# Last normalization with tokens on partitions, in two halves

## The diff under test

Step 7 goes on all three engines. `x` is transposed before it is normalized, with tokens on partitions afterwards: channels 0 to 511 (tiles 0 to 3) go into `M` between the products of `pg` 2 and `ple` 2, channels 512 to 1023 into `pj` after `ple` 3. ScalarE squares each transposed half with a sum over the row; the first half's sums become a bias for Ln (with epsilon), the second half's are added in Ln, and Exp gives the root per token. VectorE copies out with the root as a scalar per partition and the weights `g_final_2` as a tile `gfb`, which a new transfer broadcasts to all partitions ahead of the gate weights.

```diff
--- before.py
+++ after.py
@@ -322,6 +322,7 @@
         pt_hi = at("pt_hi", 96, [P, 2, T], F32R)
         pt_lo = at("pt_lo", 100, [P, 2, T], F32R)
         otok = at("otok", 64, [P, 4, D])
+        gfb = at("gfb", 168, [P, D])
 
         off = [201.0]
 
@@ -643,11 +644,12 @@
                 further_blocks(sp, nov, block_in)
 
                 sp.wait_ge(s("experts_done"), 1)
+                sp.dma_start(gfb[:, :], I["g_final_2"].partition_broadcast(P)).then_inc(s("wr_in"), 16)
                 for n in range(n_moe, len(units)):
                     load_unit(n)
             if moe:
                 for t in range(TT):
-                    sp.wait_ge(s("otok_odd" if t % 2 else "otok_even"), t // 2 + 1)
+                    sp.wait_ge(s("otok_odd" if t % 2 else "otok_even"), 2 * (t // 2) + 2)
                     sp.dma_start(out[0, P * t:P * t + P, :], otok[:, t, :]).then_inc(s("out_done"), 16)
                 sp.wait_ge(s("out_done"), 16 * TT)
             else:
@@ -1270,6 +1272,13 @@
                         act.wait_ge(*read_out(g - 1))
                     act.wait_ge(*done)
                     V.send(A(sg[:, :, :], banks, ACT.Sigmoid), free)
+                    if j == 2:
+                        act.wait_ge(s("o_turned"), 1)
+                        V.settle()
+                        for t in range(TT):
+                            V.send(A(y[:, t, :], M[:, t, :], ACT.Square, accum_out=bna[:, t, 0:1]), s("sq_ready"))
+                    elif j == 3:
+                        ln_table()
                 if g in step_after:
                     step(step_after[g])
                     if step_after[g] == 5 and moe:
@@ -1280,10 +1289,12 @@
                         continue
                 advance(g + 2)
             if moe:
-                step(7)
-                for t in range(1, TT, 2):
-                    act.wait_ge(s("o_turned"), t + 1)
-                    V.send(A(otok[:, t, :], pj[:, 2:4, :].rearrange("p a b -> p (a b)"), ACT.Copy), s("otok_odd"))
+                act.wait_ge(s("fin_ready"), 1)
+                for t in range(TT):
+                    act.wait_ge(s("o_turned"), t + 2)
+                    V.link(A(y[:, t, :], pj[:, t, :], ACT.Square, accum_out=bna[:, t, 1:2]))
+                    V.link(A(lbt[:, 0, t:t + 1], bna[:, t, 1:2], ACT.Ln, bias=lbt[:, 1, t:t + 1], scale=1.0 / D))
+                    V.send(A(lbt[:, 0, t:t + 1], lbt[:, 0, t:t + 1], ACT.Exp, scale=-0.5), s("rstd_ready"))
             else:
                 V.settle()
                 V.send(A(stage[:, 0, 0:1], zero[:, :], ACT.Copy), s("test_done"))
@@ -1980,6 +1991,9 @@
                     V.link(TN(tmp[:, :, :], banks, sg[:, :, :], ALU.mult), free)
                     for i in range(2):
                         V.send(TN(x[:, 2 * j + i, :], x[:, 2 * j + i, :], tmp[:, i, :], ALU.add), s("x_new"))
+                    if j == 2:
+                        dve.wait_ge(s("sq_ready"), SQUARED[7] + TT)
+                        V.send(TS(lbt[:, 1, :], bna[:, :, 0], 1.0 / D, EPS, ALU.mult, ALU.add), s("fin_ready"))
                 for c in chunk_after.get(g, ()):
                     if c:
                         V.settle()
@@ -1994,10 +2008,13 @@
                         continue
                 advance(g + 2)
             if moe:
-                step(7)
-                for t in range(0, TT, 2):
-                    dve.wait_ge(s("o_turned"), t + 1)
-                    V.link(v.tensor_copy(otok[:, t, :], pj[:, 0:2, :].rearrange("p a b -> p (a b)")), s("otok_even"))
+                dve.wait_ge(s("wr_in"), 48)
+                for t in range(TT):
+                    dve.wait_ge(s("rstd_ready"), WHOLE[7] + t + 1)
+                    for half, rows in enumerate((M[:, t, :], pj[:, t, :])):
+                        c = slice(T * half, T * half + T)
+                        V.send(STT(otok[:, t, c], rows, lbt[:, 0, t:t + 1], gfb[:, c], ALU.mult, ALU.mult),
+                               s("otok_odd" if t % 2 else "otok_even"))
             if not moe:
                 V.settle(); V.send(v.memset(acc[:, 0, 0:1], 0.0), s("test_done"))
 
@@ -2424,6 +2441,13 @@
                     ssd_ecs(n)
                 elif slot == 2:
                     ssd_yoff(n)
+
+            def turn_half_rows(banks, half, t):
+
+                for i in range(4):
+                    ins = turn(banks[:, t, P * i:P * i + P], x[:, 4 * half + i, P * t:P * t + P], ident[:, :])
+                if half or t == TT - 1:
+                    ins.then_inc(s("o_turned"), 1)
 
             def hook(k, j, slot):
 
@@ -2599,6 +2623,10 @@
                                 hook(G["kind"], G["j"], k // 2)
                 if (G["kind"], G["j"]) == ("hg_i", 1):
                     gm_mix()
+                if (G["kind"], G["j"]) == ("pg", 2):
+                    pe.wait_ge(s("x_new"), 76)
+                    for t in range(TT):
+                        turn_half_rows(M, 0, t)
                 if g in step_after:
                     step(step_after[g])
                     if step_after[g] == 5 and moe:
@@ -2609,15 +2637,9 @@
                     for u in us:
                         ada_sum(u)
             if moe:
-                step(7)
-                pe.wait_ge(s("fin_ready"), 8)
+                pe.wait_ge(s("x_new"), 80)
                 for t in range(TT):
-                    if t >= 2:
-                        pe.wait_ge(s("otok_odd" if t % 2 else "otok_even"), 1)
-                    o = pj[:, 2 * (t % 2):2 * (t % 2) + 2, :].rearrange("p a b -> p (a b)")
-                    for i in range(DT):
-                        ins = turn(o[:, P * i:P * i + P], y[:, i, P * t:P * t + P], ident[:, :])
-                    ins.then_inc(s("o_turned"), 1)
+                    turn_half_rows(pj, 1, t)
 
 
 _INS = ("x", "c", "ada_w", "ada_b", "norm_g", "a_w_in", "a_conv_w", "a_w_out", "m_w_in", "m_conv_w", "m_conv_b",
```

## The computation

```python
def rmsnorm_2(x, g):
    xf = x.astype(jnp.float32)
    y = xf * lax.rsqrt(jnp.mean(xf * xf, axis=-1, keepdims=True) + EPS)
    return y.astype(x.dtype) * g

def second_block(x, p, ...):
    ...
        x = x + hier_moe(h, w_grp[i], w_exp[i], w1[i], w3[i], w2[i])
        h = rmsnorm_2(x, g_ple[i])
        x = x + jax.nn.sigmoid(h @ w_pg[i]) * (p[i] @ w_ple[i])
    return rmsnorm_2(x, g_final)
```

## Where the time went without the edit

| | us |
|---|---|
| median of three runs | 2671.9 |
| the profiled execution's own time | 2677.18 |
| its span | 2675.4 |
| busy: PE, DVE, ACT | 2460.8, 1598.8, 1232.4 |
| last gather of the experts' rows in the chain, 2556.75 to 2566.34 | 9.59 |
| sigmoid of the third gate product starts | 2632.66 |
| sigmoid of the fourth gate product starts | 2647.29 |

### Its profile

The page is one execution under the profiler, slowest core; times in us unless marked ns, Lnnn a source line. Parts: engine busy times, 40 slices in busy tenths (PEclk is TensorE's granted clock), DMA queues, the critical chain, the costliest instruction groups (busy, mean ns, idle before and its releaser), DMA issues.

```text
span 2675.4 us, 30431 instructions
## 1 busy us (share of the span) xinstructions
PE 2460.8 (92%) x11881; PEld 1969.6 (74%) x11896; DVE 1598.8 (60%) x1911; ACT 1232.4 (46%) x1362; POOL 175.2 (7%) x182
## 2 busy tenths in 40 slices
PE   6999999999899999699999999899969899999868
PEld 4888888888777777488888888778656666666646
DVE  5776764655677546453323346433369888888843
ACT  3224322223455545342222244432258888888732
POOL 1001000000000000010000100000013111222010
PEclk8999999999999999799999999999969999999969
DMA  6752655542222221012222232123369999999731
GB/s 246 243 189 79 205 173 173 180 151 64 64 66 77 79 79 64 32 64 95 95 97 92 95 99 79 48 71 102 113 221 391 395 396 397 399 397 400 311 122 55
DMA packets 249083, 447.77 MB, mean 167 GB/s; under 512 B 13936, under 2 KB 214540, under 8 KB 222604
## 3 DMA queue, kind: packets, MB, share of 16 engines
q1 hardware_dynamic: 239356, 414.75, 43.3%
q0 software_dynamic: 5344, 18.09, 2.1%
q10 hardware_dynamic: 4272, 13.37, 1.3%
HBM read 429.40 MB, written 16.78 MB: 167 GB/s over the span
## 4 chain that ended last, share of the span: by engine, by line
PE 70%; DMA 11%; DVE 8%; ACT 6%; issue 4%; ACTq 0%; POOL 0%; SPq 0%; POOLq 0%; DVEq 0%
PE pj L2045 18%; PE pj L2047 17%; PE pj L2046 17%; DMA eraw<-in_w_dram 10%; ACT ew_hi L1004 3%; DVE ew_lo L1683 2%; PE pj L2483 2%; PE pj L2485 1%; PE pj L2484 1%; PE M L2144 1%; PE M L2035 1%; PE M L2475 1%; PE M L2244 1%; ACT w_hi L816 1%; PE M L2245 1%
## 5 line engine op out<-in xcount | busy, mean ns | idle before, releaser
L1338 DVE TENSOR_TENSOR w_lo<-raw,w_hi 128x1024 fp32r<-128x1024 f32 (+1 forms) x300 | 356.1, 1220 | 484.8 <-ACT w_hi L816 484.1
L2045 PE MATMUL pj<-h_hi,w_hi 128*128 128x512 f32 x1488 | 600.9, 404 | 23.5 <-DVE w_lo L1338 16.8
L2046 PE MATMUL pj<-h_lo,w_hi 128*128 128x512 f32 x1488 | 584.5, 393 | 0.0
L2047 PE MATMUL pj<-h_hi,w_lo 128*128 128x512 f32 x1488 | 584.3, 393 | 0.0
L1683 DVE TENSOR_TENSOR ew_lo<-eraw,ew_hi 128x2048 fp32r<-128x2048 f32 x198 | 451.8, 2288 | 73.0 <-ACT ew_hi L1004 70.9
L1004 ACT ACTIVATE ew_hi<-eraw 128x2048 fp32r<-128x2048 f32 x198 | 378.5, 1914 | 67.9 <-PE pj L2253 22.9
L816 ACT ACTIVATE w_hi<-raw 128x1024 fp32r<-128x1024 f32 (+1 forms) x300 | 298.7, 1036 | 176.7 <-PE pj L2047 145.0
L2045 PEld LDWEIGHTS pj<-h_hi,w_hi 128*128 128x128 f32 x1488 | 282.6, 190 | 90.8 <-issue 32.9
L2047 PEld LDWEIGHTS pj<-h_hi,w_lo 128*128 128x128 f32 x1488 | 282.2, 190 | 61.0
L2046 PEld LDWEIGHTS pj<-h_lo,w_hi 128*128 128x128 f32 x1488 | 282.9, 190 | 58.5 <-issue 2.2
L2244 PE MATMUL M<-ew_hi,xgT 128*128 128x512 f32 x528 | 212.5, 403 | 1.9 <-DVE xgT L1688 1.9
(11 more groups left out here) (469 smaller groups left out, 3530.5 us busy)
## 6 DMA issues: line engine op xcount, KB each, us to landing
eraw<-in_w_dram SPq DMA_DIRECT2D x198, 1024.0 KB, 12.0
raw<-in_ada_w_dram SPq DMA_DIRECT2D x48, 1024.0 KB, 5.2
raw<-in_f_w_in_dram SPq DMA_DIRECT2D x44, 1024.0 KB, 5.0
raw<-in_w_in_dram SPq DMA_DIRECT2D x20, 1024.0 KB, 5.1
raw<-in_f_w_out_dram SPq DMA_DIRECT2D x16, 1024.0 KB, 5.2
raw<-in_m_w_in_dram SPq DMA_DIRECT2D x16, 1024.0 KB, 5.3
raw<-in_a_w_in_dram SPq DMA_DIRECT2D x12, 1024.0 KB, 5.1
y_rows<-ytok ACTq DMA_DIRECT2D x33, 256.0 KB, 6.4
```

The costliest lines, as they stand in the source:

```text
L1338: V.send(TN(w_lo[:, q % 4, 0:z - b, :], raw[:, n % 3, b - s0:z - s0, :], w_hi[:, q % 4, 0:z - b, :].bitcast(F32), ALU.subtract), s("lo_rea ...
L2045: mm(o, wh, hi[:, k, :], start=k == 0, stop=False)
L2046: mm(o, wh, lo[:, k, :], start=False, stop=False)
L2047: ins = mm(o, wl, hi[:, k, :], start=False, stop=k == G["nk"] - 1)
```

## Measured

New time over old: 0.9964, so close to no change.

The kernel after takes 2663.34 us (median of 7 runs, 2661.76 to 2666.6), the kernel before beside it 2672.69 us (7 runs, 2671.67 to 2677.38). The ratio is 0.9964, 95% interval 0.9952 to 0.9975: 9.35 us less by the medians, 6.7 to 12.8 us less by the interval. The profiled execution after took 2663.34 us, its span is 2661.6 us; that of before was one of its longer ones, 2677.18 us.

What follows compares the result with a forecast made beforehand. The prediction took a relay of TensorE, ScalarE and VectorE after the third gate product, and a tail without overlap, as the bounds. Terms -11.5 + 4.8 + 0.8 = -5.9 took 2671.9 to 2666.0 us, range 2662.5 to 2670.0.

Steps and rivals of the forecast that it cites:

- The tail: After the last x addition to the end of the span: 22.9 us before, 11.3 forecast, so 11.5 us less.
- transposes and handover: In the tail: four transposes of 0.206 us each and their handover, 1.2 us.
- square, Ln and Exp: In the tail: a square of about 0.65 us, Ln and Exp on one column near 0.2 each, together 1.2.
- eight scalings: In the tail: eight scalings at the old 0.67 us each, 5.5 us with the first one's latency.
- the store: At the end of the tail: the last store as before, 3.4 us.
- The fourth gate product: In the relay after the third gate product: late by 4.5 us, taken as 4.8 because row sums may lengthen squares.
- The 16 transposes between the products: Added in the relay ahead of the fourth gate product: 3.3 us.
- the four squares: On ScalarE in the relay, queued ahead of the weight copy: about 0.55 us each, 2.2 us.
- The strongest case for a slower kernel: Row sum doubles a square (2.6 us in relay, 2.6 in tail), broadcast delays gather 4 us: about 2674.5; slower 0.06.
- the broadcast of 0.5 MB: Weights sent while the experts' rows are gathered: 1.3 us at near 400 GB/s, of which 0.8 was counted.
- The sum: Whole kernel: -11.5 + 4.8 + 0.8 = -5.9 us, so 2671.9 becomes 2666.0.

## Review

### Why the prediction held, and which of its steps did not

The main cause of the gain is the tail after the last addition to `x`: 22.85 us before, 11.07 after. The squares, the column sums by TensorE and the root on 512 columns took 6.4 us of it behind the addition, the scaling pass over all of `x` 5.4 us, 32 transposes 6.6 us, the last copy and the store 4.4. Now the row sums come with the squares, Ln and Exp work on one column (0.29 and 0.20 us by the records), and scaling and copying out are one pass. Against this stand 4.7 us by which the fourth gate product ends later and about 0.6 us lost in the gather. The sum is -11.8 + 4.7 + 0.6 = -6.5 us, and the two profiles, cut at the last row copy of the experts, differ by 6.6.

- The tail was forecast at 11.3 us and took 11.07. Its terms held one by one: transposes and handover 1.2 forecast, 1.28 measured; square, Ln and Exp 1.2 and 1.35; eight scalings 5.5 and 5.35; the store 3.4 and 3.1. The rates had been read from the end of the kernel before, and the work ran under the same conditions: its transposes too ran at half clock (granted clock 0.50 from 2650.5 to 2652.5).
- The fourth gate product was forecast to start 4.8 us late. It started only 3.1 us late and ended 4.69 late, by the distance from the third to the fourth sigmoid. So this step was right only in its total, and that by luck: one term was 1.5 us too large, and a cost of 1.6 us, the clock's, was missing. The 16 transposes between the products were put at 3.3 us, by the 0.206 us of the last ones in the kernel before; they took 1.76 us, 0.11 each. The rate had been read from a stretch at a low clock, as the stretch table of the kernel before shows (start and end, length, busy time of TensorE, its weight loads, VectorE, ScalarE and GpSimd, then the granted clock as a share of 2.4 GHz, the share of the DMA engines and GB/s; 0.50 is 1.2 GHz):

```profile
2640.00:2649.00 9.00, 9.00 (x41) 7.47 (x40) 0.31 (x1) 1.69 (x2) 0.00 (x0) 1.00 0.00 0
...
2664.00:2672.00 8.00, 6.59 (x32) 6.34 (x32) 2.77 (x3) 2.02 (x2) 0.00 (x0) 0.61 0.33 135
```

- That the four squares would hold up ScalarE's weight copies had been foreseen (2.2 us forecast, 2.3 measured). What this does to the clock had not: TensorE stood still for 2.05 us, and its next product ran at half pace from 2632.97 to 2636.36, eight matmuls of about 0.43 us instead of 0.23. The same table after the change:

```profile
2625.00:2630.00 5.00, 5.00 (x32) 4.33 (x30) 0.00 (x0) 3.39 (x10) 0.00 (x0) 1.00 0.01 3
2630.00:2634.00 4.00, 1.95 (x7) 1.32 (x6) 2.83 (x3) 2.47 (x4) 0.00 (x0) 0.86 0.00 0
2634.00:2640.00 6.00, 6.00 (x23) 4.83 (x22) 2.73 (x5) 0.00 (x0) 0.00 (x0) 0.81 0.00 0
```

  The granted clock is 1.00 until 2630 and low in parts of the two stretches behind it.
  With the standstill filled by further transposes and nothing else changed, the distance between the third and the fourth sigmoid fell from 19.32 to 17.69 us; with the weight copies made ahead of the squares it fell to 15.38 us and the clock stayed at 1.00; with all transposes after the last addition it was 14.64, as before the change. The delay thus splits into 3.1 us of later start (0.8 of it ScalarE's wait for the transposes, 2.3 the squares) and 1.6 us of clock. The Trainium skill, TensorE: Matmul & The Clock Gate, section What's actually happening, gives 1.2 GHz as the clock of an idle TensorE and 2.4 GHz as that of a busy one; the trace agrees, with 0.43 us for a matmul after the wait and 0.23 otherwise.
- The strongest case for a slower kernel, that a row sum doubles a square and that the broadcast holds up the gather by 4 us, did not come: a square with its sum took 0.57 us from start to start, 0.53 without (the one reads from PSUM, the other from SBUF). The Trainium skill, Trainium Kernel Development and Optimization, section Key Constraints, says that transfers from different queues run on the same 16 DMA engines and interleave. The trace agrees: the broadcast of 0.5 MB, added alone to the kernel before, moved the first square behind the gather by 1.06 us, and in the change as made it came 0.6 and 0.7 us later; 0.8 had been counted.
- The sum was forecast at -5.9 us and is -6.6 on the part of the kernel that the change touches. The medians differ by more, 9.35 us and in a second comparison 8.1 us, which puts the measured 2663.34 us into the fast end of the forecast range. Nothing ties this rest to the change: the same program, profiled twice, reached the last row copy of the experts at 2538.2 and at 2543.2 us and took 123.4 and 123.3 us from there on. Nor does it come with the other kernels that were changed in the same place: with all transposes after the last addition the median fell by 9.9 us and the part behind the last row copy by 9.9, with the standstill ahead of the fourth gate product filled by 8.75 and 9.15. What makes the earlier stretch vary was seen only in part. Between the profiles before and after, at about 645 and 708 us, 3.2 us of difference arise where TensorE's clock rose at different moments; the two profiles of the changed kernel drift apart by 2.7 us between 636 and 711 us, so this needs no change of the program. The experts' stretch, with its DMA engines 96% busy in both, adds 3 to 4 us more between before and after. No run held either of these fixed, so how much of a median's shift each makes is left open.

Half of the transposes went ahead of the last product to shorten the tail. With all of them after it the tail took 12.53 us instead of 11.07, and the fourth gate product lost nothing: 120.1 us from the last row copy on, against 123.4. That part of the change costs three times what it gains.

### What to carry to other kernels

A normalization at the very end of a kernel is worth taking apart: with tokens on partitions, row sums come with the squares, the root is one column, and scaling is part of copying out, here 11.8 us of a tail of 22.85. Before work is put into a gap of one engine, ask what it queues ahead of: four squares of 0.57 us ahead of a weight copy held up TensorE, and moving that copy ahead of them gave 3.9 us back in that stretch. Take a rate only from a stretch whose granted clock is that of the place where the work will run, and judge effects of a few microseconds by the stretch they act in, since the whole moved by 5 us with nothing changed.

### What the runs showed of the hardware

- The clock fell after a standstill of TensorE of only 2.05 us, and not at once: the first two matmuls behind it started 0.31 and 0.25 us apart, those from 2632.97 on 0.43 us, up to 2636.4. A second profile of the same kernel shows the same. In the kernel before, the waits for the weights ahead of the third and the fourth gate product, 0.75 us each by the records, had left it at 1.00.
- The row sum of ScalarE is an instruction of its own in the trace, 0.19 to 0.22 us long, but overlapping: a square with it took only 0.04 us more from start to start than one without, which read from SBUF instead of PSUM.
- The same standstill can leave TensorE at either clock. Ahead of the tail's transposes it stood still for 2.70 us in the change as made and in the kernel with the filler. In the one the granted clock was 0.50 in the microsecond behind it, in the other still 1.00 up to 2650.5 and 0.78 in the next: four transposes took 1.13 and 0.67 us in the chain, the tail 11.07 and 10.56 us. That the filler, 17 us earlier, is the cause is not shown.
